# Token operand tiles of the first feed-forward stage: rows 528 columns apart in place of 512

## The chip, the cores and the metric

The kernel runs as one program on one core of one Trainium2 chip. The metric is the device time of one execution in microseconds (us), the median of three runs. TensorE does the matrix products and reads its operands from the on-chip memory SBUF; ScalarE (ACT), VectorE (DVE) and GpSimd (POOL) prepare operands and consume results; the DMA engines move data between SBUF and the chip's main memory, on transfers that SyncE (SP) issues for the most part.

## The reference, cut to what matters

The reference is one encoder layer over 2560 tokens (2048 of a prompt, 512 of a sample) of width 1024: a normalisation, one input projection, neighbourhood attention beside a bidirectional state-space mixer, an output projection, and a feed-forward block. The change touches the first half of the feed-forward block alone:

```python
h2 = rmsnorm(x, norm2_w)
return x + (jax.nn.silu(h2 @ w_gate) * (h2 @ w_up)) @ w_down      # D_MODEL 1024, D_FF 2816
```

## The kernel before, in words

The program is a sequence of stages with a barrier between them: input projection (tiles named `i_...`), attention (`a_...`) and state-space mixer (`s_...`, `c_...`), output projection (`o_...`), first feed-forward stage (`u_...`, function `ffn_up_phase`), second feed-forward stage (`d_...`). In the four projection and feed-forward stages each float32 operand is split into a high and a low part of type fp32r, and a product is three matmuls that accumulate in one bank: high by high, high by low, low by high (`split_products`, lines 65 to 67 of the profile).

**The first feed-forward stage.** Products with `w_gate` and `w_up` are made by a seven-product scheme for two-by-two blocks (Strassen's, in Winograd's form). The output projection has already written the seven token operands to `h_ops`, and seven weight operands per step come from `w_ops` and `w_ffn`. Tokens are worked on in three blocks of 512, 384 and 384 pairs of tokens (`BLOCK_N`). For a block all seven token operands lie in SBUF: `u_h_hi` and `u_h_lo` have the shape [128, 7 slots, 4, 512], that is 28 rows of 512 float32 columns in each partition, and row number 4j + k is the part k (of four parts of 128 of the contraction) of operand j. In the blocks of 384 the first 384 columns of each row are used. Eleven steps ("pairs") per block go over the output features. Each step has 14 products (seven operands by two matrices), each product four parts, each part three matmuls with a row of `u_h_hi` or `u_h_lo` as the moving operand and 128 columns of `u_w_hi` or `u_w_lo` as the stationary one. That makes 14 x 4 x 3 = 168 matmuls per step, 33 steps, 5544 matmuls; every one of the 28 rows is the moving operand of six matmuls in each step, 198 in all.

**What sets the order.** The order is written out by hand. SP loads weights of step g + 1 into the ring of 14 as the products of step g end; ACT makes the high part (line 2310 for weights, 2315 and 2320 for tokens), DVE the low part (2370, 2376, 2382), ten places of the ring ahead; TensorE waits for a counter of finished low parts. Token operands are loaded at the stage's start (line 2282 for operand 0, in four pieces, line 2262 for the other six) and reloaded during the last step of blocks 0 and 1. ACT and DVE also carry the results out of the accumulator `u_acc` (lines 2334 to 2441).

**Where the tiles stand.** In the built program tiles follow each other in SBUF in the order of their declaration, each rounded up to 32 bytes. In bytes of each partition: `u_h_hi` starts at 16512, `u_h_lo` at 73856, `u_w_hi` at 131200, `u_w_lo` at 159872, and all of these are 128 past a multiple of 512. Stage d: `d_hi` 57472 and `d_lo` 98432, also 128 past a multiple of 512, for both operands. Stage o: `o_w_hi` 49856, `o_w_lo` 82624, `o_mix_hi` 123584, `o_mix_lo` 131776, all 192 past a multiple of 512 (and so 64 past one of 128). Stage i: `i_w_hi` 34464 and `i_w_lo` 50848 are 160 past a multiple of 512 (32 past one of 64), `i_h_hi` 116480 and `i_h_lo` 132864 are 256 past it. In all four stages rows and slices follow at multiples of 512 bytes, so these remainders hold for every operand of every matmul of the stage.

Of the kernel before, what the change touches and what calls it, by code (L numbers as in the profile page):

```python
# [5 lines left out]
ALU = mybir.AluOpType  # L6
ACT = mybir.ActivationFunctionType
AX_X = mybir.AxisListType.X
F32 = mybir.dt.float32
F32R = mybir.dt.float32r  # L10
BF16 = mybir.dt.bfloat16

P = 128
# [1201 lines left out]
def ssd_phase(nc, xcT, z_s, pick, mixT, scan):  # L1215
# [14 lines left out]
    GW = GH * HEAD  # L1230
    A_, NB, E_, DT, CD, W_ = (H2 * i for i in range(6))
    KX, KB = D_SSM // P, GROUPS

    with ExitStack() as ctx:
# [33 lines left out]
        with ExitStack() as ctx1:  # L1268
# [71 lines left out]
            with nc.Block() as block:  # L1340
# [19 lines left out]
                def _(dve):  # L1360
                    done = [0]

                    def link(ins):

                        done[0] += 1
                        ins.then_inc(chain, 1)
                        dve.wait_ge(chain, done[0])
# [3 lines left out]
                    def cols(c, d=None):  # L1371
                        a, b = (0, H2) if d is None else (d * HEADS, (d + 1) * HEADS)
                        return tab[:, :, c + a:c + b]
# [32 lines left out]
                    dve.wait_ge(log_made, 1)  # L1406
                    link(dve.scalar_tensor_tensor(cols(NB, 0), half(pf, 0), -1.0, half(na, 0), ALU.mult, ALU.add))
                    link(dve.tensor_tensor(cols(NB, 1), half(px, 1), half(na, 1), ALU.add))
                    link(dve.tensor_copy(half(u, 0), half(pf, 0)))
# [153 lines left out]
        with ExitStack() as ctx2:  # L1563
# [83 lines left out]
            with nc.Block() as block:  # L1647
# [129 lines left out]
                def _(act):  # L1777
                    def decays(i, par, quarters):
                        c = chunk(i, par)
                        act.wait_ge(y_ready[par], i)  # L1780
                        for q in quarters:
# [10 lines left out]
                            for h in range(GH):  # L1792
                                at = NB + d * HEADS + g * GH + h
                                last = act.activation(decay[:, par, q, h], ps_r[q % 2][:, h], ACT.Exp,
# [371 lines left out]
def ffn_up_phase(nc, h_ops, w_ffn, w_ops, hid_ops):  # L2166
    KH = KD // 2
    SLOTS = 7
# [2 lines left out]
    BLOCK_N = (512, 384, 384)  # L2171
    BLOCK_AT = (0, 512, 896)
    NB = 512
    BANK = (0, 1, 2, 3, 0, 2, 3)
    QUARTER = {0: 1, 4: 2, 5: 3}
    SUM = {1: 1, 2: 2, 3: 0, 6: 3}
# [2 lines left out]
    with ExitStack() as ctx:  # L2179
        def sb(name, shape, dt=F32):  # L2180
            return ctx.enter_context(nc.sbuf_tensor("u_" + name, shape, dt))
# [3 lines left out]
        def some(name, n):  # L2185
            return [sem(f"{name}{i}") for i in range(n)]

        h_hi = sb("h_hi", [P, SLOTS, KH, NB], F32R)
        h_lo = sb("h_lo", [P, SLOTS, KH, NB], F32R)
        w_hi = sb("w_hi", [P, RING, KH * P], F32R)  # L2190
        w_lo = sb("w_lo", [P, RING, KH * P], F32R)
        w_raw = sb("w_raw", [P, 2 * len(QUARTER), KH * P])
# [8 lines left out]
        first_loaded = some("first_loaded", KH)  # L2201
        first_hi_done = sem("first_hi_done")
# [47 lines left out]
        @block.sync  # L2250
        def _(sp):
            def load_w(g, n):
                i, j, mat = g % FP, n // 2, n % 2
                if j in QUARTER:
                    src = w_ffn[i, mat, :, QUARTER[j]].rearrange("p k c -> p (k c)")
                else:
                    src = w_ops[i, mat, :, SUM[j]]
                sp.dma_start(weights(n), src).then_inc(w_loaded[n], 16)

            def load_h(b, j):  # L2260
                n = BLOCK_N[b]
                sp.dma_start(h_lo[:, j, :, 0:n].bitcast(F32), h_ops[j, :, :, BLOCK_AT[b]:BLOCK_AT[b] + n]) \
                  .then_inc(h_loaded[j], 16)

            def put(g, j, tile):
                b, i = g // FP, g % FP
                n = BLOCK_N[b]
                return sp.dma_start(hid_ops[j, i, :, BLOCK_AT[b]:BLOCK_AT[b] + n], tile[:, 0:n])

            def store_hid(g, k):  # L2270
                j, c = ((5, C22), (0, C11), (2, C21))[k]
                sp.wait_ge(hid_made, 4 * g + k + 1)
                put(g, j, hid[:, c]).then_inc(hid_stored[c], 16)

            def store_comb(g):
                for k, j in enumerate((3, 4, 1, 6)):
                    sp.wait_ge(comb_made, 4 * g + k + 1)
                    put(g, j, gate[:, k]).then_inc(comb_stored, 16)

            load_w(0, 0)  # L2280
            for k in range(KH):
                sp.dma_start(h_lo[:, 0, k].bitcast(F32), h_ops[0, :, k, 0:NB]).then_inc(first_loaded[k], 16)
                if k == 1:
                    load_w(0, 1)
            for n in range(2, RING):
                if n % 2 == 0:
                    load_h(0, n // 2)
                load_w(0, n)
            for g in range(3 * FP):
                end = g == 3 * FP - 1  # L2290
                for n in range(RING):
                    sp.wait_ge(product_done, RING * g + n + 1)
                    if not end:
                        load_w(g + 1, n)
                    if not end and g % FP == FP - 1 and n % 2:
                        load_h(g // FP + 1, n // 2)
                    if n == 2 and g > 0:
                        store_comb(g - 1)
                    if n in (9, 11, 13):
                        store_hid(g, (n - 9) // 2)  # L2300
            store_comb(3 * FP - 1)
            for c in (C11, C21, C22):
                sp.wait_ge(hid_stored[c], 16 * 3 * FP)
            sp.wait_ge(comb_stored, 64 * 3 * FP)

        @block.scalar
        def _(act):
            def split_w(g, n):
                act.wait_ge(w_loaded[n], 16 * (g + 1))
                act.copy(w_hi[:, n], weights(n)).then_inc(w_hi_done, 1)  # L2310

            def split_h(b, j):
                n = BLOCK_N[b]
                act.wait_ge(h_loaded[j], 16 * (b + (j > 0)))
                act.copy(h_hi[:, j, :, 0:n], h_lo[:, j, :, 0:n].bitcast(F32)).then_inc(h_hi_done, 1)

            def split_first():
                for k in range(KH):
                    act.wait_ge(first_loaded[k], 16)
                    act.copy(h_hi[:, 0, k], h_lo[:, 0, k].bitcast(F32)).then_inc(first_hi_done, 1)  # L2320

            def silu(b, g, c, s):
                n = BLOCK_N[b]
                act.wait_ge(s, g + 1)
                act.activation(gate[:, c, 0:n], gate[:, c, 0:n], ACT.Silu).then_inc(silu_done, 1)  # L2325

            def pair(b, g, new_h, end):
                size = BLOCK_N[b]
                for n in range(RING):
                    j, mat = n // 2, n % 2  # L2330
                    if j == 0:
                        act.wait_ge(product_done, RING * g + n + 1)
                        wait(act, c12_out[mat], g)
                        act.copy(u2[:, mat, 0:size], acc[:, mat, BANK[0], 0:size]).then_inc(p1_out[mat], 1)
                    if n == 7:
                        silu(b, g, C22, c22_out[0])
                    if n == 8:
                        act.wait_ge(product_done, RING * g + n + 1)
                        wait(act, comb_stored, 64 * g)
                        wait(act, hid_made, 4 * g)  # L2340
                        act.activation(gate[:, C11, 0:size], acc[:, 0, BANK[4], 0:size], ACT.Silu).then_inc(c11_out[0], 1)
                    if n == 11:
                        silu(b, g, C21, c21_out[0])
                    if n == 13:
                        silu(b, g, C12, c12_out[0])
                    if n < LAG:
                        split_w(g, n + RING - LAG)
                    elif not end:
                        split_w(g + 1, n - LAG)
                    if new_h:  # L2350
                        for j in reloads(n):
                            split_h(b + 1, j)

            act.preload_act_table(ACT.Silu)
            split_w(0, 0)
            split_first()
            split_w(0, 1)
            for n in range(2, RING - LAG):
                if n % 2 == 0:
                    split_h(0, n // 2)  # L2360
                split_w(0, n)
            for j in range((RING - LAG) // 2, SLOTS):
                split_h(0, j)
            pairs(act, pair)

        @block.vector
        def _(dve):
# [11 lines left out]
            def split_first():  # L2379
                for k in range(KH):  # L2380
                    dve.wait_ge(first_hi_done, k + 1)
                    dve.tensor_tensor(h_lo[:, 0, k], h_lo[:, 0, k].bitcast(F32), h_hi[:, 0, k].bitcast(F32), ALU.subtract) \  # L2382
                       .then_inc(first_lo_done, 1)

            def times_gate(b, g, c, s, k):
# [17 lines left out]
            def evict(b, g, j, mat):  # L2403
                n = BLOCK_N[b]
                out = gate if mat == 0 else hid
                bank = acc[:, mat, BANK[j], 0:n]
                add2, add3 = u2[:, mat, 0:n], u3[:, mat, 0:n]
# [62 lines left out]
        def _(pe):  # L2470
            def product(b, g, n, first):
# [9 lines left out]
                if mat == 0 and (b > 0 or j > 0):  # L2481
                    pe.wait_ge(h_lo_done, SLOTS * b + j)
                out = acc[:, mat, BANK[j], 0:size]
                for k in range(KH):
# [332 lines left out]
```

## Time and profile before

| | |
|---|---|
| runs, median of 3 | 3337.83 us (3317.0, 3337.83, 3339.95) |
| the profiled execution, its own time | 3319.8 us |
| its span, first to last instruction | 3317.7 us |
| mean granted clock of TensorE over the span | 0.965 |
| TensorE matmuls, busy share of the span | 93% |

How to read it: all rows below are of the one profiled execution, and times in them count from its span's start. Matmuls overlap in TensorE's pipeline, so a matmul's own duration (390 ns for 512 columns) is longer than its share of the engine; what a matmul costs is the distance from its start to the next one's start, and the sections below read that distance. The granted clock is 1.00 at 2.4 GHz and 0.50 at 1.2 GHz.

### The profile page before, as it was taken

To read this page: it belongs to the slowest core of one execution; us is meant where nothing else is said; L and a number is where in the kernel's file an instruction comes from. 1 tells how busy PE (TensorE), PEld (TensorE's weight loads), DVE (VectorE), ACT (ScalarE), POOL (GpSimd) and SP (SyncE) were. 2 spreads that over 40 slices of the span, in tenths; PEclk is the share of its full clock that TensorE was granted. 3 is DMA by queue.
4 is the path that set the end of the run, shared out by engine and by line. 5 is a ranking of instruction groups with operands and counts; after the bars stand their busy time and mean duration, and the time that the engine had idled before them with its cause. 6 is when DMAs were issued, how large, how long until landed. Compare 5 with 4: busy or idle time off the path is not lost. (4 is left out here: it accounts for less than half of the span.)

```text
span 3317.7 us, 47134 instructions
## 1 busy us (share of the span) xinstructions
PE 3093.0 (93%) x15816; PEld 2653.9 (80%) x15816; DVE 1930.1 (58%) x2831; ACT 1385.5 (42%) x2631; POOL 617.9 (19%) x587
## 2 busy tenths in 40 slices
PE   7999999995999688879969999999999998999999
PEld 6877877774889656668858888899999997887887
DVE  3346555563667548944455555766676665455655
ACT  3334334342778447732243323433343333334443
POOL 5353535511111056812210000000000000000000
PEclk9999999996999898989989999999999999999999
DMA  8686858677665132356664444655575556666775
GB/s 279 233 282 224 315 200 317 218 264 144 139 142 120 41 91 73 92 198 215 201 231 143 152 143 141 226 174 172 174 243 175 168 176 215 227 218 231 275 249 209
DMA packets 499889, 640.87 MB, mean 193 GB/s; under 512 B 174512, under 2 KB 299872, under 8 KB 495328
## 3 DMA queue, kind: packets, MB, share of 16 engines
q1 hardware_dynamic: 473280, 533.21, 51.3%
q0 software_dynamic: 23600, 100.80, 8.5%
q10 hardware_dynamic: 2880, 5.24, 0.4%
q8 instruction: 69, 1.13, 0.1%
q14 instruction: 60, 0.49, 0.0%
HBM read 461.93 MB, written 177.75 MB: 193 GB/s over the span
## 5 line engine op out<-in xcount | busy, mean ns | idle before, releaser
L65 PE MATMUL u_acc<-u_h_hi,u_w_hi 128*128 128x384 f32 (+1 forms) x1848 | 653.1, 353 | 23.4 <-DVE u_h_lo L2382 20.0
L66 PE MATMUL u_acc<-u_h_lo,u_w_hi 128*128 128x384 f32 (+1 forms) x1848 | 652.6, 353 | 0.0
L67 PE MATMUL u_acc<-u_h_hi,u_w_lo 128*128 128x384 f32 (+1 forms) x1848 | 652.6, 353 | 0.0
L65 PEld LDWEIGHTS u_acc<-u_h_hi,u_w_hi 128*128 128x128 f32 x1848 | 347.8, 188 | 49.3 <-DVE u_w_lo L2370 24.6
L66 PEld LDWEIGHTS u_acc<-u_h_lo,u_w_hi 128*128 128x128 f32 x1848 | 347.8, 188 | 24.4
L67 PEld LDWEIGHTS u_acc<-u_h_hi,u_w_lo 128*128 128x128 f32 x1848 | 347.8, 188 | 24.3
L2626 ACT CAST d_hi<-d_raw 128x896 fp32r<-128x896 f32 (+1 forms) x231 | 224.2, 979 | 280.7 <-DMA d_raw<-hid_ops 151.0
L460 DVE TENSOR_TENSOR i_w_lo<-i_raw,i_w_hi 128x2048 fp32r<-128x2048 f32 x60 | 154.6, 2576 | 299.2 <-ACT i_w_hi L332 299.2
L65 PE MATMUL d_acc<-d_hi 128*128 128x512 f32 x770 | 301.8, 392 | 16.8 <-DVE d_lo L2647 12.6
L2647 DVE TENSOR_TENSOR d_lo<-d_raw,d_hi 128x896 fp32r<-128x896 f32 (+1 forms) x231 | 252.0, 1132 | 111.9 <-ACT d_hi L2626 106.8
L67 PE MATMUL d_acc<-d_hi,d_lo 128*128 128x512 f32 x770 | 301.4, 391 | 0.0
L66 PE MATMUL d_acc<-d_lo,d_hi 128*128 128x512 f32 x770 | 301.3, 391 | 0.0
L65 PE MATMUL i_acc<-i_w_hi,i_h_hi 128*128 128x512 f32 x640 | 257.2, 402 | 12.4 <-DVE i_ev L524 11.9
L66 PE MATMUL i_acc<-i_w_lo,i_h_hi 128*128 128x512 f32 x640 | 255.1, 399 | 0.0
L67 PE MATMUL i_acc<-i_w_hi,i_h_lo 128*128 128x512 f32 x640 | 255.0, 398 | 0.0
L2325 ACT ACTIVATE u_gate<-u_gate 128x384 f32<-128x384 f32 (+1 forms) x99 | 55.6, 562 | 395.2 <-DVE u_gate L2425 202.2
L2370 DVE TENSOR_TENSOR u_w_lo<-u_w_lo,u_w_hi 128x512 fp32r<-128x512 f32 x264 | 180.5, 685 | 49.2 <-ACT u_w_hi L2310 42.2
L65 PEld LDWEIGHTS d_acc<-d_hi 128*128 128x128 f32 x770 | 145.7, 189 | 48.3 <-DVE d_lo L2647 12.9
L332 ACT CAST i_w_hi<-i_raw 128x2048 fp32r<-128x2048 f32 x60 | 114.5, 1908 | 144.1 <-PE i_acc L67 140.0
L2310 ACT CAST u_w_hi<-u_w_lo 128x512 fp32r<-128x512 f32 x264 | 152.6, 616 | 43.3 <-DMA u_w_lo<-w_ops 43.3
L67 PEld LDWEIGHTS d_acc<-d_hi,d_lo 128*128 128x128 f32 x770 | 145.5, 189 | 30.5
L66 PEld LDWEIGHTS d_acc<-d_lo,d_hi 128*128 128x128 f32 x770 | 145.7, 189 | 30.3
(262 smaller groups left out, 5810.4 us busy)
## 6 DMA issues: line engine op xcount, KB each, us to landing
u_w_lo<-w_ops SPq DMA_DIRECT2D x264, 256.0 KB, 2.9
i_raw<-w_in_dram SPq DMA_DIRECT2D x60, 1024.0 KB, 6.9
u_w_raw<-w_ffn_dram SPq DMA_DIRECT2D x198, 256.0 KB, 3.1
d_raw<-wd_ops SPq DMA_DIRECT2D x132, 256.0 KB, 5.5
d_raw<-hid_ops SPq DMA_DIRECT2D x154, 192.0 KB, 6.0
d_raw<-w_down_dram SPq DMA_DIRECT2D x99, 256.0 KB, 5.6
i_ops<-w_ffn_dram POOLq DMA_DIRECT2D x44, 512.0 KB, 6.5
w_ops<-i_ops POOLq DMA_DIRECT2D x22, 1024.0 KB, 6.5
```

What stands on the lines that cost most here:

```text
L65: pe.matmul(out, w_hi, x_hi, start=first, stop=False, skip_group_check=resumed)
L66: pe.matmul(out, w_hi, x_lo, start=False, stop=False, skip_group_check=resumed)
L67: return pe.matmul(out, w_lo, x_hi, start=False, stop=last, skip_group_check=resumed)
L332: act.copy(w_hi[:, par], raw[:, par]).then_inc(slot_hi_done[par], 1)
L460: dve.tensor_tensor(w_lo[:, par], raw[:, par], w_hi[:, par].bitcast(F32), ALU.subtract) \
L2310: act.copy(w_hi[:, n], weights(n)).then_inc(w_hi_done, 1)
L2325: act.activation(gate[:, c, 0:n], gate[:, c, 0:n], ACT.Silu).then_inc(silu_done, 1)
L2370: dve.tensor_tensor(w_lo[:, n], weights(n), w_hi[:, n].bitcast(F32), ALU.subtract) \
L2626: act.copy(hi[:, r, 0:TB + w], raw[:, r, 0:TB + w]).then_inc(hi_done, 1)
L2647: dve.tensor_tensor(lo[:, r, 0:TB + w], raw[:, r, 0:TB + w], hi[:, r, 0:TB + w].bitcast(F32), ALU.subtract) \
```

## The change

Each row of `u_h_hi` and of `u_h_lo` gets 16 unused columns behind its 512, so rows start 528 columns (2112 bytes) apart in place of 512 (2048 bytes). Accesses that took a whole row now name its first 512 columns; no computation, transfer, wait or instruction is added, removed or moved.

```diff
     NB = 512
+    PITCH_H = NB + 16
 ...
-        h_hi = sb("h_hi", [P, SLOTS, KH, NB], F32R)
-        h_lo = sb("h_lo", [P, SLOTS, KH, NB], F32R)
+        h_hi = sb("h_hi", [P, SLOTS, KH, PITCH_H], F32R)
+        h_lo = sb("h_lo", [P, SLOTS, KH, PITCH_H], F32R)
 ...
-                sp.dma_start(h_lo[:, 0, k].bitcast(F32), h_ops[0, :, k, 0:NB]).then_inc(first_loaded[k], 16)
+                sp.dma_start(h_lo[:, 0, k, 0:NB].bitcast(F32), h_ops[0, :, k, 0:NB]).then_inc(first_loaded[k], 16)
 ...
-                    act.copy(h_hi[:, 0, k], h_lo[:, 0, k].bitcast(F32)).then_inc(first_hi_done, 1)
+                    act.copy(h_hi[:, 0, k, 0:NB], h_lo[:, 0, k, 0:NB].bitcast(F32)).then_inc(first_hi_done, 1)
 ...
-                    dve.tensor_tensor(h_lo[:, 0, k], h_lo[:, 0, k].bitcast(F32), h_hi[:, 0, k].bitcast(F32), ALU.subtract) \
+                    dve.tensor_tensor(h_lo[:, 0, k, 0:NB], h_lo[:, 0, k, 0:NB].bitcast(F32), h_hi[:, 0, k, 0:NB].bitcast(F32),
+                                      ALU.subtract) \
                        .then_inc(first_lo_done, 1)
```

The two tiles grow by 7 x 4 x 16 x 4 = 1792 bytes of each partition, so every later tile of the stage moves up: `u_h_lo` to 75648, `u_w_hi` to 134784, `u_w_lo` to 163456. Both weight tiles stay 128 bytes past a multiple of 512. Row r of `u_h_hi` now starts 128 + 64r bytes, row r of `u_h_lo` 384 + 64r bytes past a multiple of 512, so all rows still start at multiples of 64 bytes, the odd ones no longer at multiples of 128. The whole operand of the first block was one run of 2048 columns in each partition and is now four runs of 512. On ACT, at the stage's start, that stands as follows before:

```order
796 L2354 ACT_TABLE_LOAD
797 L2310 CAST u_w_hi<-u_w_raw 128x512
798 L2320 CAST u_h_hi<-u_h_lo 128x512 x4
799 L2310 CAST u_w_hi<-u_w_raw 128x512
800 L2315 CAST u_h_hi<-u_h_lo 128x2048
801 L2310 CAST u_w_hi<-u_w_lo 128x512 x2
```

and with the change:

```order
796 L2355 ACT_TABLE_LOAD
797 L2311 CAST u_w_hi<-u_w_raw 128x512
798 L2321 CAST u_h_hi<-u_h_lo 128x512 x4
799 L2311 CAST u_w_hi<-u_w_raw 128x512
800 L2316 CAST u_h_hi<-u_h_lo 128x4x512
801 L2311 CAST u_w_hi<-u_w_lo 128x512 x2
```

The places are the same; only the shape of the casts of operands 1 to 6 of the first block differs (six on ACT, and the six subtractions on DVE in the same way). In the other two blocks these casts had four runs, of 384 columns, already.

## Rows read from the trace of the kernel before

**Rows 1.** The page: span, and busy time of each engine.

```profile
span 3317.7 us, 47134 instructions
PE 3093.0 (93%) x15816; PEld 2653.9 (80%) x15816; DVE 1930.1 (58%) x2831; ACT 1385.5 (42%) x2631; POOL 617.9 (19%) x587
```

**Rows 2.** TensorE by stretch: length, busy (matmuls), granted clock, DMA share, GB/s.

```profile
54.00:58.00 4.00, 4.00 (x19) 1.00 1.01 360
680.00:718.00 38.00, 38.00 (x164) 1.00 0.60 204
1549.00:1552.00 3.00, 3.00 (x15) 1.00 0.95 292
1696.00:1712.00 16.00, 12.71 (x38) 0.75 1.05 384
1860.00:2122.00 262.00, 262.00 (x1157) 1.00 0.49 159
2140.00:2440.00 300.00, 300.00 (x1732) 1.00 0.58 183
```

**Rows 3.** Group by shape, 1690 to 2770 us: busy us, mean ns | idle before.

```profile
L65 PE MATMUL u_acc<-u_h_hi,u_w_hi 128*128 128x512 f32 x616 | 241.6, 392 | 23.4 <-DVE u_h_lo L2382 20.0 <-DVE u_w_lo L2370 3.1 <-issue 0.3
```

**Rows 4.** Timeline of TensorE, stage u, first block: start us, duration us, instruction.

```profile
1859.82 0.39 PE L65 MATMUL u_acc<-u_h_hi,u_w_hi 128*128 128x512 f32 x1
...
1862.54 0.39 PE L65 MATMUL u_acc<-u_h_hi,u_w_hi 128*128 128x512 f32 x1
```

**Rows 5.** Timeline of TensorE, stage u, second block.

```profile
2299.80 0.33 PE L65 MATMUL u_acc<-u_h_hi,u_w_hi 128*128 128x384 f32 x1
...
2302.40 0.33 PE L65 MATMUL u_acc<-u_h_hi,u_w_hi 128*128 128x384 f32 x1
```

**Rows 6.** Timeline of TensorE, stages o and d.

```profile
1549.54 0.39 PE L65 MATMUL o_acc<-o_w_hi,o_mix_hi 128*128 128x512 f32 x1
...
1551.58 0.39 PE L65 MATMUL o_acc<-o_w_hi,o_mix_hi 128*128 128x512 f32 x1
...
3050.08 0.39 PE L65 MATMUL d_acc<-d_hi 128*128 128x512 f32 x1
...
3052.80 0.39 PE L65 MATMUL d_acc<-d_hi 128*128 128x512 f32 x1
```

**Rows 7.** Timeline of TensorE, stage i: token tile moving, then weight tile moving.

```profile
54.95 0.39 PE L65 MATMUL i_acc<-i_h_hi,i_w_hi 128*128 128x512 f32 x1
...
57.05 0.39 PE L65 MATMUL i_acc<-i_h_hi,i_w_hi 128*128 128x512 f32 x1
...
688.09 0.39 PE L65 MATMUL i_acc<-i_w_hi,i_h_hi 128*128 128x512 f32 x1
...
690.20 0.40 PE L65 MATMUL i_acc<-i_w_hi,i_h_hi 128*128 128x512 f32 x1
```

**Rows 8.** Groups by shape, ACT and DVE on the token tiles: busy us, mean ns.

```profile
L2376 DVE TENSOR_TENSOR u_h_lo<-u_h_lo,u_h_hi 128x1536 fp32r<-128x1536 f32 x14 | 24.4, 1754 | 2.6 <-ACT u_h_hi L2315 2.6
...
L2315 ACT CAST u_h_hi<-u_h_lo 128x1536 fp32r<-128x1536 f32 x14 | 20.7, 1481 | 13.1 <-DMA u_h_lo<-h_ops 13.1
...
L2376 DVE TENSOR_TENSOR u_h_lo<-u_h_lo,u_h_hi 128x2048 fp32r<-128x2048 f32 x6 | 13.8, 2292 | 8.2 <-ACT u_h_hi L2315 8.2
...
L2315 ACT CAST u_h_hi<-u_h_lo 128x2048 fp32r<-128x2048 f32 x6 | 11.5, 1910 | 9.7 <-DMA u_h_lo<-h_ops 9.7
...
L2382 DVE TENSOR_TENSOR u_h_lo<-u_h_lo,u_h_hi 128x512 fp32r<-128x512 f32 x4 | 2.7, 692 | 1.5 <-ACT u_h_hi L2320 1.4
L2320 ACT CAST u_h_hi<-u_h_lo 128x512 fp32r<-128x512 f32 x4 | 2.5, 619 | 1.7 <-DMA u_h_lo<-h_ops 1.5
```

**Rows 9.** Timeline of the stage's start, TensorE and DVE (idle before <-releaser).

```profile
1707.19 0.57 PE L65 MATMUL u_acc<-u_h_hi,u_w_hi 128*128 128x512 f32 x1 [3.14 <-DVE u_w_lo L2370]
...
1712.38 2.29 DVE L2376 TENSOR_TENSOR u_h_lo<-u_h_lo,u_h_hi 128x2048 fp32r<-128x2048 f32 x1 [0.58 <-ACT u_h_hi L2315]
...
1716.44 2.29 DVE L2376 TENSOR_TENSOR u_h_lo<-u_h_lo,u_h_hi 128x2048 fp32r<-128x2048 f32 x1 [0.57 <-ACT u_h_hi L2315]
```

## The prediction, made before the result was known

> **What bounds the kernel now.** The page's first part comes first: TensorE is busy for 93% of the span, DVE for 58%, ACT for 42% [rows 1]. Then the stretches that belong to the stage of the change [rows 2]: from 1860 to 2122 us and from 2140 to 2440 us TensorE is busy every microsecond, at the full granted clock, 2.4 GHz. The one stretch that is different is the stage's start, 1696 to 1712 us, with 12.71 us of matmul in 16, a granted clock of 0.75 and a DMA share of 1.05. The groups by shape say how much TensorE waits in the stage: the first matmul line stood idle for 23.4 us before its matmuls of 512 columns, 20.0 of them before the stage's very first one [rows 3], 3.14 before operand 1 [rows 9]. So the stage, some 1068 us, is a row of 5544 matmuls without gaps, and what counts is the distance from one matmul's start to the next.
>
> That distance is read from the timeline. In the first block 12 matmuls lie between 1859.82 and 1862.54, 226.7 ns each [rows 4]; in the second, 15 lie between 2299.80 and 2302.40, 173.3 ns each [rows 5]. At 2.4 GHz, one column per clock, 512 columns are 213.3 ns and 384 columns 160.0 ns. Both distances are 13.3 ns longer than that, so there is a fixed part per matmul, whatever its length. Stages o and d show the same: nine matmuls in 2.04 us and twelve in 2.72 us, 226.7 ns [rows 6]. Stage i does not: nine matmuls take 2.10 us with the token tile as the moving operand and 2.11 us with the weight tile, 233.3 and 234.4 ns [rows 7], at a granted clock of 1.00 too [rows 2]. So a matmul of the same shape can cost up to 7.8 ns more or less in this kernel, and stage i is the one in which an operand starts 32 bytes past a multiple of 64 and in which moving and stationary operand have different remainders by 512 (160 and 256).
>
> **The change, part by part.** No instruction, wait or transfer is added, removed or moved on any queue, SP's and POOL's included. Four things could change.
>
> *The matmuls.* After the change rows start at multiples of 64 bytes, half of them no longer at multiples of 128. Stage o has all its operands 64 bytes past a multiple of 128 and runs at 226.7 ns like stages u and d, which have theirs at multiples of 128 [rows 4, 6]. So a start at 64 past 128 costs nothing by itself, and I take 0 ns for the matmuls. The row's length in use is unchanged, 512 or 384 columns in one run. The bounds: on the slow side stage i's excess, 234.4 - 226.7 = 7.8 ns (unrounded) for each of 5544, 43 us; on the fast side the whole fixed part, 13.3 ns for each, 74 us. Both ends rest on something that is not shown for this change; the row nearest to it is stage o's, at the middle. A rule is to be weighed here. By the Trainium skill (SBUF — State Buffer, Door 1: The DMA port swizzle, the note on cachelines) SBUF is read in lines of 16 bytes, and each step to a new line costs something. By that rule this term is 0 as well, as 2112 is a whole number of such lines, but 32 bytes past 64 would be harmless in the same way, and stage i is slower; so the rows do not bear out that this line is the only size that matters, and I do not lean on it.
>
> *ACT and DVE.* Twelve instructions, six on each, go from one run of 2048 to four of 512 columns. The price of a broken run is seen in the blocks of 384. ACT takes 619 ns for 512 columns and 1910 for 2048 [rows 8], so 0.840 ns a column, and 1536 columns in one run would be 619 + 1024 x 0.840 = 1480 ns; four runs of 384 take 1481. DVE: 692 and 2292 give 1.042 ns a column and 1759 ns, against 1754 measured. So the price lies between -5 and +1 ns for one instruction. Only operand 1's pair lies on the path at the start (TensorE waits 3.14 us there); for the rest TensorE is the later one. I take 0; the bounds are under 0.02 us.
>
> *The token loads.* Seven operands of a megabyte come in at the stage's start, with the DMA engines saturated (share 1.05, 384 GB/s) [rows 2]. A row was 2048 bytes on the side of main memory before and stays so; only the place in SBUF differs. If the pieces went slower, operand 1 would come later, and TensorE's 3.14 us would grow. The low parts of operands follow each other at 1712.38 and 1716.44 [rows 9], 4.06 us apart, and TensorE needs 2 x 12 x 0.2267 = 5.44 us for one operand. So loads up to 34% slower would cost only operand 1's share, 0.34 x 4.06 = 1.4 us. That is the upper bound; the lower one is minus the 3.14 us of wait. The reloads at a block's end are hidden: in the second block the matmuls of 384 columns run without a gap [rows 2]. I take 0: the packets keep their length.
>
> *The tiles behind.* The weight tiles, `u_gate` and `u_hid` move by 3584 bytes and keep their remainders by 512. Nothing, for the same reason as the matmuls.
>
> The sum is 0 us on the profiled execution's 3319.8 us (span 3317.7 and 2.1 us around it). The three runs shown have a median of 3337.8, 18 us above that execution; two lie at 3338 to 3340 and one at 3317, so the kernel has a spread of 0.7% of its own. The forecast for the median is 3338 us.
>
> **The rivals.**
>
> *Slower: moving and stationary operand must match.* Before the change both operands have the same remainder by 512 in stages u, o and d (128, 192 and 128), and these stages are the ones that run at 226.7 ns; in stage i they differ, and it is slower [rows 4, 6, 7]. If what counts is that the two agree, the change breaks it. Row r of the high tile then agrees with the weights for r = 0, 8, 16, 24 and of the low tile for r = 4, 12, 20. A row of the high tile is read by 132 matmuls, one of the low tile by 66: 4 x 132 + 3 x 66 = 726 still agree, 4818 do not, at 7.8 ns each 37.6 us. The time would be 3375 us, 1.1% slower. It decides from 7 ns per matmul up; below that it would be lost within 1%. For it: stage i is the only stage that is slower and the only one whose remainders differ. Against it: the starts 32 past 64 explain stage i just as well, and that is the simpler condition, on one operand instead of a pair.
>
> *Half as bad: a start off 128 bytes costs something when the other operand is on it.* Stage o has both off it, so this mixture is not in the trace. 14 of 28 rows, 2772 matmuls, 21.6 us: 3359 us, 0.65% slower, which counts as no change.
>
> *Faster: the fixed part is a clash of equal starts.* Rows of 2048 bytes put every moving operand at the same remainder as the weights that are being loaded meanwhile. If the 13.3 ns come from that, 4818 matmuls lose them: 64 us, 3274 us, 1.9% faster. For it: the 13.3 ns stand in all three stages with equal remainders. Against it: the one stage with other remainders has more on top, not less [rows 7]. The Trainium skill (TensorE: Matmul & The Clock Gate, Back-to-back issue gap) gives N / 2.4 + 2.5 ns for the distance of warm matmuls, so 215.8 ns for 512 columns; if the change reached that, it would give 10.9 x 4818 = 53 us as an estimate. No fp32r matmul in this trace gets there. The same skill (SBUF — State Buffer, Who interferes with whom) says that TensorE never waits on another user of SBUF, which speaks against this rival; the even 226.7 and 173.3 ns beside busy ACT, DVE and DMA engines agree.
>
> *The change does not reach the chip* cannot be: the shapes of the casts have changed in the built program.
>
> **How the numbers follow.** No effect 0.80, mismatch of operands 0.07, half the rows 0.05, clash removed 0.08. One per cent is about what a measurement of this kernel can tell from no change, as unchanged runs differ by 0.7%. The case without effect gives a median between 3312 and 3346 (the lowest and highest run, a little widened). The range goes from 3312 to 3362, which takes in the half-rows case and so some 0.83; the mismatch and the clash are left out. Faster by over 1%: 0.08 from the clash and 0.01 for chance, 0.09. Slower by over 1%: 0.07 and 0.01, 0.08. The same: 0.83.
>
> **What would show it.** If I am right, the timeline of the changed kernel has 226.7 and 173.3 ns between matmul starts again, all through the stage. The mismatch would show as 234 and 181 ns on all but a few rows, the half-rows case as the two values by turns, three matmuls of each; the clash as 213 to 216 and 160 to 163 ns. Slower loads would show as more than 3.14 us of wait before operand 1 alone; casts as other means than 1910 and 2292 ns. I am wrong if the distance moves in either direction, or if a gap appears in the second block's matmuls where now there is none.

## The result and the profile after

The changed kernel takes 3345.65 us (median of 18 runs, 3331.85 to 3355.82), the kernel before 3328.85 us in 18 runs of the same kind (3315.59 to 3339.95). The ratio is 1.0052, with a 95% interval from 1.0036 to 1.0068. So it is slower by half a per cent, some 17 us: under the one per cent that was called no change beforehand, inside the range, and not nothing.

The profiled execution of the changed kernel has this span. It is 36.0 us longer than that of [rows 1].

```profile
span 3353.7 us, 47134 instructions
```

Half of the 36 us lies in the stage of the change. The first row below is the first matmul line of stage u in the kernel before, from the view of one tile (duration min/median/max in ns, first and last start in us):

```profile
L65 PE MATMUL u_acc<-u_h_hi,u_w_hi x1848: 333/334/763, 1696.2 to 2763.1; 128*128 128x384 f32 x123, 128*128 128x512 f32 x62
```

and the second the same line after:

```profile
L65 PE MATMUL u_acc<-u_h_hi,u_w_hi x1848: 332/340/766, 1714.3 to 2799.4; 128*128 128x384 f32 x123, 128*128 128x512 f32 x62
```

From first to last start this is 1066.9 us before and 1085.1 after: 18.2 us. The other half was there before the stage began, as 1714.3 against 1696.2 shows. The mixer stages, where nothing was changed, account for most of that. The stretch view has for them, before (length, then busy time of PE, PEld, DVE, ACT and POOL, granted clock, DMA share, GB/s):

```profile
1124.00:1435.00 311.00, 236.59 (x1427) 170.00 (x1428) 220.06 (x318) 182.21 (x632) 177.20 (x163) 0.88 0.30 87
```

and after, the same 1427 matmuls in 14 us more at a lower clock:

```profile
1129.00:1454.00 325.00, 250.52 (x1427) 179.87 (x1428) 211.49 (x319) 182.51 (x633) 171.72 (x163) 0.84 0.29 84
```

That part is the scatter of a single execution: in the ten traces of this study the stretch from the last matmul of stage i to the first of stage o, which no run changes, takes 651.8 us at a mean granted clock of 0.90 and up to 670.6 us at 0.87. The 18.2 us of stage u agree with the difference of the medians, 16.8 us. Inside stage u TensorE is still busy all the time at the full clock, but fewer matmuls fit into the same stretch, 1133 in place of 1157 and 1692 in place of 1732 [rows 2]:

```profile
1860.00:2122.00 262.00, 262.00 (x1133) 1.00 0.46 142
2140.00:2440.00 300.00, 300.00 (x1692) 1.00 0.58 179
```

The timeline of TensorE gives the distance. Twelve matmuls (four rows) lie between the first two starts, 24 between the second two:

```profile
1989.94 0.39 PE L65 MATMUL u_acc<-u_h_hi,u_w_hi 128*128 128x512 f32 x1
...
1992.72 0.39 PE L65 MATMUL u_acc<-u_h_hi,u_w_hi 128*128 128x512 f32 x1
...
2300.18 0.34 PE L65 MATMUL u_acc<-u_h_hi,u_w_hi 128*128 128x384 f32 x1
...
2304.41 0.34 PE L65 MATMUL u_acc<-u_h_hi,u_w_hi 128*128 128x384 f32 x1
```

2.78 us by 12 is 231.7 ns in place of 226.7 [rows 4], and 4.23 us by 24 is 176.2 in place of 173.3 [rows 5]. Over the blocks, the first step of the first one left out (it holds the waits at the stage's start), the starts give 231.67 and 176.11 ns. The distances repeat every four rows, that is every 256 bytes of offset: the three matmuls of rows 0, 1, 2 and 3 take 690, 698, 697 and 695 ns in the first block (680 before) and 523, 531, 522 and 537 ns in the others (520 before), and rows 4 to 7 the same again. 1848 x 5.0 + 3696 x 2.8 ns is 19.6 us; the first step, waits included, was about a microsecond shorter than this would make it, hence 18.2.

What was forecast at nothing beside the matmuls did stay at nothing. The lines show the groups by shape of the six broken casts and subtractions, and from the timeline the wait before operand 1:

```profile
L2377 DVE TENSOR_TENSOR u_h_lo<-u_h_lo,u_h_hi 128x2048 fp32r<-128x2048 f32 x6 | 13.8, 2293 | 7.2 <-ACT u_h_hi L2316 7.2
L2316 ACT CAST u_h_hi<-u_h_lo 128x2048 fp32r<-128x2048 f32 x6 | 11.4, 1908 | 8.7 <-DMA u_h_lo<-h_ops 8.7
...
1724.86 0.50 PE L65 MATMUL u_acc<-u_h_hi,u_w_hi 128*128 128x512 f32 x1 [2.50 <-DVE u_w_lo L2371]
```

2293 and 1908 ns answer to 2292 and 1910 [rows 8], 2.50 us of wait to 3.14 [rows 9].

### The profile page after: what moved, and what is told of

Its sections match the earlier page's. It is cut to its first block and busy times, and to the rows that moved or that the text cites. A ratio compares the mean times of both kernels' runs of the same rounds, so it can differ in the third digit from the quotient of the medians.

```text
span 3353.7 us, 47134 instructions
## 1 busy us (share of the span) xinstructions
PE 3127.0 (93%) x15816; PEld 2675.3 (80%) x15816; DVE 1922.9 (57%) x2831; ACT 1385.5 (41%) x2631; POOL 605.0 (18%) x587
## 5 line engine op out<-in xcount | busy, mean ns | idle before, releaser
L65 PE MATMUL u_acc<-u_h_hi,u_w_hi 128*128 128x384 f32 (+1 forms) x1848 | 659.4, 357 | 22.4 <-DVE u_h_lo L2383 19.9
L66 PE MATMUL u_acc<-u_h_lo,u_w_hi 128*128 128x384 f32 (+1 forms) x1848 | 663.8, 359 | 0.0
L67 PE MATMUL u_acc<-u_h_hi,u_w_lo 128*128 128x384 f32 (+1 forms) x1848 | 658.2, 356 | 0.0
L65 PEld LDWEIGHTS u_acc<-u_h_hi,u_w_hi 128*128 128x128 f32 x1848 | 347.6, 188 | 51.3 <-DVE u_w_lo L2371 23.1
L67 PEld LDWEIGHTS u_acc<-u_h_hi,u_w_lo 128*128 128x128 f32 x1848 | 349.4, 189 | 26.5
L65 PE MATMUL d_acc<-d_hi 128*128 128x512 f32 x770 | 301.6, 392 | 17.0 <-DVE d_lo L2649 12.8
L67 PE MATMUL d_acc<-d_hi,d_lo 128*128 128x512 f32 x770 | 301.1, 391 | 0.0
L65 PE MATMUL i_acc<-i_w_hi,i_h_hi 128*128 128x512 f32 x640 | 257.0, 402 | 13.7 <-DVE i_ev L524 13.7
L67 PE MATMUL i_acc<-i_w_hi,i_h_lo 128*128 128x512 f32 x640 | 255.2, 399 | 0.0
L65 PEld LDWEIGHTS d_acc<-d_hi 128*128 128x128 f32 x770 | 145.6, 189 | 48.6 <-DVE d_lo L2649 13.1
L67 PEld LDWEIGHTS d_acc<-d_hi,d_lo 128*128 128x128 f32 x770 | 145.5, 189 | 30.4
```

The source lines that it names most:

```text
L65: pe.matmul(out, w_hi, x_hi, start=first, stop=False, skip_group_check=resumed)
L66: pe.matmul(out, w_hi, x_lo, start=False, stop=False, skip_group_check=resumed)
L67: return pe.matmul(out, w_lo, x_hi, start=False, stop=last, skip_group_check=resumed)
```

## The experiments

Three theories. **A**: a matmul's distance depends on the offset, by 256 bytes, between its moving row and the stationary slices. **B**: it depends on the step from one row's remainder to the next one's; a constant offset is free. **C**: the pad itself costs, by way of other engines. In stage u of the kernel before all rows and slices stand 128 bytes past a multiple of 256, so offset and step are both 0. Offsets below are moving minus stationary start, by 256. Only e5 was timed in several executions; every other experiment is one profiled execution, and the stage's own length (first to last matmul start, all three lines) and its distances are what is compared, since whole runs scatter by 0.7%. In the traces these scatter far less: stage u, left alone in e5, took 1067.6 us there against 1067.3 in the kernel before. Distances "over the block" are means from the first start to the last, for the first block from its second step on.

**e1, pads per operand.** The four rows of an operand stay together; each operand stands 32 bytes further than the one before.

```diff
-        h_hi = sb("h_hi", [P, SLOTS, KH, NB], F32R)
+        h_hi = sb("h_hi", [P, SLOTS, KH * NB + 8], F32R)      # h_lo likewise; a gap of 32 bytes behind each tile
```

> Kernel before with 8 unused columns (32 bytes) behind each operand of four rows, not behind each row: the four rows of operand j all stand 32j bytes past the weights' remainder by 256 (0, 32, 64, ... 192). Theory A (what counts is how far the moving row stands from the stationary slice, by 256 bytes): operand 0 at 226.7 ns per matmul, each other operand at a distance of its own that holds for its inner rows too, 231 to 236 ns; the stage from first to last matmul start takes 1080 to 1095 us in place of 1067. Theory B (what costs is the step from one row's remainder to the next one's, a constant offset is free): inner rows k = 1 and 2 of all seven operands at 226.7 ns, only the rows at an operand's edge longer; the stage takes 1070 to 1075 us. Theory C (any pad behind the rows costs, by way of ACT, DVE or DMA): all rows longer alike, operand 0 too.

The timeline, where each row is the first matmul of an operand in one step of the first block, 24 matmuls apart; the last row opens the next step:

```profile
1904.17 0.39 PE L65 MATMUL u_acc<-u_h_hi,u_w_hi 128*128 128x512 f32 x1
...
1909.63 0.40 PE L65 MATMUL u_acc<-u_h_hi,u_w_hi 128*128 128x512 f32 x1
...
1915.24 0.40 PE L65 MATMUL u_acc<-u_h_hi,u_w_hi 128*128 128x512 f32 x1
...
1920.74 0.40 PE L65 MATMUL u_acc<-u_h_hi,u_w_hi 128*128 128x512 f32 x1
...
1926.35 0.40 PE L65 MATMUL u_acc<-u_h_hi,u_w_hi 128*128 128x512 f32 x1
...
1931.95 0.40 PE L65 MATMUL u_acc<-u_h_hi,u_w_hi 128*128 128x512 f32 x1
...
1937.57 0.40 PE L65 MATMUL u_acc<-u_h_hi,u_w_hi 128*128 128x512 f32 x1
...
1943.17 0.39 PE L65 MATMUL u_acc<-u_h_hi,u_w_hi 128*128 128x512 f32 x1
```

Operand 0 takes 5.46 us, 227.5 ns a matmul; operand 2 (offset 64) 5.50 us, 229; the others 5.60 to 5.62, 233 to 234. The inner rows have these values too (offset 128: 233.3), so a step is not needed: theory B alone is out, and C with it, as operand 0 stays at its old pace. Operand 2 came out below A's 231 to 236. In the blocks of 384 offsets of 0, 32 and 64 give 173.3 to 173.5 ns, 96 to 160 give 176.0 to 176.6, and 192 gives 174.8. The stage takes 1081.3 us, in A's interval. A had not foreseen that some offsets cost nothing at 384 columns.

**e2, e7, e8, one constant offset each.** Only the weight tiles move, and with them the tiles declared behind; rows, pitch and instructions are those of the kernel before.

```diff
+        gap = sb("gap", [P, 16])                               # e2: 64 bytes; e7: 32 columns; e8: 48
         w_hi = sb("w_hi", [P, RING, KH * P], F32R)
```

> Kernel before with rows 512 columns apart, and 64 unused bytes ahead of the weight tiles: every row stands 128, every stationary slice 192 past a multiple of 256. Theory A: all 5544 matmuls longer, by 4 to 8 ns, the stage 1085 to 1105 us. Theory B: no step anywhere, 226.7 and 173.3 ns, the stage 1067 us. Theory C: the rows are not padded, 1067 us.

> Kernel before with 128 unused bytes ahead of the weight tiles, as e2 with another offset: all rows at 128, all slices at 0 past a multiple of 256, no step anywhere. If a constant offset decides by itself, the values of e1's operand 4 (offset 128): 233.2 ns in the first block, 175.9 in the others, the stage 1089 us. If e1's operand 4 was slow in the blocks of 384 only because its neighbours have other offsets (the step between rows, theory B in part): 173.3 there, the stage 1079 us.

> The same with 192 bytes: moving rows 64 bytes past the slices' remainder by 256. If a constant offset decides by itself, the values of e1's operand 2 (offset 64): 228.9 ns in the first block, 173.3 in the others, the stage 1071 us. If neighbours matter, something else in the first block, between 226.7 and 233.5.

Timelines, twelve matmuls of the first block, then 18 (e2, e8) or 15 (e7) of the third. e2, offset 192:

```profile
2000.03 0.40 PE L65 MATMUL u_acc<-u_h_hi,u_w_hi 128*128 128x512 f32 x1
...
2002.83 0.40 PE L65 MATMUL u_acc<-u_h_hi,u_w_hi 128*128 128x512 f32 x1
...
2499.74 0.34 PE L65 MATMUL u_acc<-u_h_hi,u_w_hi 128*128 128x384 f32 x1
...
2502.86 0.34 PE L65 MATMUL u_acc<-u_h_hi,u_w_hi 128*128 128x384 f32 x1
```

e7, offset 128:

```profile
1999.97 0.39 PE L65 MATMUL u_acc<-u_h_hi,u_w_hi 128*128 128x512 f32 x1
...
2002.77 0.39 PE L65 MATMUL u_acc<-u_h_hi,u_w_hi 128*128 128x512 f32 x1
...
2500.09 0.34 PE L65 MATMUL u_acc<-u_h_hi,u_w_hi 128*128 128x384 f32 x1
...
2502.73 0.34 PE L65 MATMUL u_acc<-u_h_hi,u_w_hi 128*128 128x384 f32 x1
```

e8, offset 64:

```profile
1999.87 0.39 PE L65 MATMUL u_acc<-u_h_hi,u_w_hi 128*128 128x512 f32 x1
...
2002.62 0.39 PE L65 MATMUL u_acc<-u_h_hi,u_w_hi 128*128 128x512 f32 x1
...
2499.85 0.34 PE L65 MATMUL u_acc<-u_h_hi,u_w_hi 128*128 128x384 f32 x1
...
2502.97 0.34 PE L65 MATMUL u_acc<-u_h_hi,u_w_hi 128*128 128x384 f32 x1
```

| constant offset | 512 columns, ns | 384 columns, ns | stage, us |
|---|---|---|---|
| 0 (before) | 226.7 | 173.3 | 1067.3 |
| 64 (e8) | 228.9 | 173.3 | 1071.5 |
| 128 (e7) | 233.3 | 176.0 | 1089.3 |
| 192 (e2) | 233.3 | 173.3 | 1078.3 |

(Over the blocks.) With nothing changed but the place of the weight tiles and those behind, the stage is 4 to 22 us longer. e7 and e8 came out as theory A had read them off e1 (1089 and 1071 us forecast); e2 came out below A's 1085 to 1105 us, because its offset costs nothing at 384 columns. So offset matters by itself, and its price depends on the row's length. It is the offset and not the place of either operand: e1 moves the rows and leaves the remainders of all other tiles as they were, e7 and e8 move the weights, and offsets of 64 and 128 have the same price both ways. But these prices do not add up to the change: rows 0 to 3 go through all four offsets, and the mean of the table is 230.6 and 174.0 ns, where 231.7 and 176.1 were measured.

Nor is a price that of a single matmul. In e7 every matmul of the third block has the same offset, and yet one in five takes about 182 ns and the other four 173 to 176; products go by threes, so the long one falls on another line each time (here behind L65, then behind L67):

```profile
2500.61 0.34 PE L65 MATMUL u_acc<-u_h_hi,u_w_hi 128*128 128x384 f32 x1
2500.80 0.34 PE L66 MATMUL u_acc<-u_h_lo,u_w_hi 128*128 128x384 f32 x1
...
2501.49 0.34 PE L67 MATMUL u_acc<-u_h_hi,u_w_lo 128*128 128x384 f32 x1
2501.68 0.34 PE L65 MATMUL u_acc<-u_h_hi,u_w_hi 128*128 128x384 f32 x1
```

In its first block 229 and 238 ns alternate. So a distance hangs on more than the matmul's own offset, and only means over many matmuls can be compared.

**e3, e4, e6, pitch against step.** With blocks of 448, 448 and 384 there is room for more pad. e3 pads rows of 448 by 16 columns, e4 by 64; e6 is e3 with the four slices of a weight operand stepping along with the rows.

```diff
-    BLOCK_N = (512, 384, 384)
-    NB = 512
+    BLOCK_N = (448, 448, 384)
+    NB = 448
+    PITCH_H = 464                                              # e4: 512
...
-        w_hi = sb("w_hi", [P, RING, KH * P], F32R)
+        w_hi = sb("w_hi", [P, RING, KH, P + 16], F32R)         # e6 only, w_lo likewise
```

> Blocks of 448, 448 and 384 pairs of tokens in place of 512, 384, 384 (the same columns in all), rows of 448 columns with 16 unused ones behind each, so rows step by 64 bytes as in the change, in another pitch (1856 bytes). Without the step 448 columns would take 448 / 2.4 + 13.3 = 200.0 ns. Theories A and B: 203 to 206 ns on the mean in the first two blocks and 176 in the third, the pattern of the change with its period of four rows; the stage 1080 to 1090 us. Theory C: the same.

> The same blocks of 448, 448, 384, rows of 448 columns with 64 unused ones behind each (256 bytes), so every row keeps the remainder by 256 although it is padded. Theories A and B: 200.0 ns in the first two blocks and 173.3 in the third, the stage 1067 us. Theory C (the pad itself): slower than 1067 by some 15 us, as the change.

> As e3 (blocks of 448, 448, 384, rows 464 columns apart), and the four slices of each weight operand 144 columns apart in place of 128, so the slice for row 4j + k steps by 64 bytes with k as the row does: each row again meets a slice of its own remainder by 256, though both change from row to row. Theory A: third block back at 173.3 ns in place of 176.1, the first two at the 202.5 of e4; ACT's and DVE's weight splits cost some ns more and stay hidden. Theory B (the step itself costs): 176 ns in the third block as in e3.

Third block, 24 matmuls between the two starts of each. e3:

```profile
2600.01 0.34 PE L65 MATMUL u_acc<-u_h_hi,u_w_hi 128*128 128x384 f32 x1
...
2604.24 0.34 PE L65 MATMUL u_acc<-u_h_hi,u_w_hi 128*128 128x384 f32 x1
```

e4:

```profile
2600.02 0.33 PE L65 MATMUL u_acc<-u_h_hi,u_w_hi 128*128 128x384 f32 x1
...
2604.18 0.33 PE L65 MATMUL u_acc<-u_h_hi,u_w_hi 128*128 128x384 f32 x1
```

e6:

```profile
2599.96 0.33 PE L65 MATMUL u_acc<-u_h_hi,u_w_hi 128*128 128x384 f32 x1
...
2604.16 0.33 PE L65 MATMUL u_acc<-u_h_hi,u_w_hi 128*128 128x384 f32 x1
```

4.23, 4.16 and 4.20 us, which is 176.2, 173.3 and 175.0 ns a matmul. In e4 the rows of this block stand 2048 bytes apart with 128 unused columns behind each, exactly as in the kernel before, so its 173.3 ns tests nothing new; beside it e3 has fewer unused columns, 80, and pays the price of the change. The remainder counts, not the pad, and this too speaks against C. With matched slices (e6) 1.7 of the 2.8 ns stay. Theory A alone would have had 173.3 there, and B 176. So steps cost something even where each row meets a slice of its own remainder; rows and slices both step in e6, and which of the two costs is not told apart. In the first two blocks the forecasts of 200.0 ns (e4) and 203 to 206 (e3) were wrong, and e4's stage with them, 1077.2 us for 1067: 448 columns take 202.7 ns without step or offset (e4), 16.0 above 448 / 2.4 and not 13.3, and 202.2 with them (e3, e6). There a step of 64 bytes costs nothing, and the stage of e3 (1080.7 us) is longer than that of e4 by its third block alone.

**e5, the other direction.** If remainders are the cause, stage i, which has them unequal [rows 7], can be cured.

```diff
         eps = sb("eps", [P, 1])
+        gap_1 = sb("gap_1", [P, 24])
         raw = sb("raw", [P, 2, 2 * KD * P])
...
         x_rstd = sb("x_rstd", [P, TT])
+        gap_2 = sb("gap_2", [P, 40])
         h_f = sb("h_f", [P, KD, TB])
```

> Kernel before, stage u untouched; in stage i 96 unused bytes ahead of the raw weight tile and 160 ahead of the token tiles, so that weight and token tiles of stage i all start at multiples of 256 bytes (before: 160 and 0 past one). Theory A (the offset of moving row to stationary slice by 256 bytes): stage i's matmuls fall from 233 to 234 ns to 226.7, 2896 matmuls x 7 ns = 20 us less on the time, ratio 0.994; stage u at 226.7 and 173.3 as before. Its rival (stage i is slow for another reason, traffic of POOL's transfers or the stage's tiles as such): 233 to 234 ns stay, ratio 1.000.

Timeline of stage i, twelve matmuls with the weight tile moving:

```profile
688.27 0.39 PE L65 MATMUL i_acc<-i_w_hi,i_h_hi 128*128 128x512 f32 x1
...
690.99 0.39 PE L65 MATMUL i_acc<-i_w_hi,i_h_hi 128*128 128x512 f32 x1
```

2.72 us, 226.7 ns in place of 234.4. The kernel takes 3316.39 us (median of 12 runs) against 3335.43 for 17 of the kernel before beside it, ratio 0.9941, interval 0.9918 to 0.9963: 19 us, near the 20 that 2896 matmuls at 7 ns should give. In the profiles stage i takes 752.5 us from first to last matmul start, against 765.6 in the kernel before and 762.7 to 776.4 in all nine traces without the cure. The weight tiles of stage i now stand 256 and its token tiles 0 past a multiple of 512, so equality by 256 is enough. 256 bytes of padding in each partition, in another stage, make the fastest kernel of this study, faster than before, and so than the changed one.

## Why the prediction was right in its range and wrong in its main term

*What bounds the stage*: right. Stage u is a gapless row of matmuls, so every nanosecond of distance shows in the time, and 18.2 us in the stage became 16.8 us in the median.

*The matmuls, 0 us*: this step failed. It read that stage o, with all operands 64 bytes past a multiple of 128, runs at 226.7 ns, and took from it that "a start at 64 past 128 costs nothing by itself". That sentence is true of the start alone and was the wrong question: in stage o moving and stationary operands have equal remainders, and all rows the same one. The change makes offsets and steps, which no stage of the trace had at multiples of 64. Measured: +5.0 ns at 512 columns, +2.8 at 384, where the prediction's own sign of being wrong was that the distance moves. By the table of constant offsets, 3.9 and 0.7 ns of that would be offset (7.2 + 2.5 us), and the remainder, near 10 us, would go to the steps. That split supposes that the two add, which is not shown. At 384 columns the size in e6 fits it (1.7 ns by steps alone, where 2.1 are left over), but the rows do not: row 2, at the one offset that costs 8 ns per row when constant, takes 522 ns, and rows 1 and 3, whose offsets cost nothing when constant, 531 and 537. At 512 columns steps without offset were not tried. What is shown is that the place of the rows costs 19.6 us in the distances; how much of it is offset and how much step stays open.

*ACT, DVE, loads, tiles behind, 0 us each*: right, with the durations shown above. The wait before operand 1 became shorter by 0.6 us, not longer.

*The rival of mismatched operands* named the condition that matters, equal remainders of moving and stationary operand, though not all of it: row 0, which agrees, pays too, 690 ns for 680. It had the period wrong, 512 bytes for 256 (rows r and r + 4, and e5), and the price: one flat value, stage i's 7.8 ns, for 4818 matmuls, 37.6 us, where the price runs from 0 to 6.7 ns with offset and length. It also lost to "the starts 32 past 64 explain stage i just as well"; e5 settled stage i by making the remainders equal, though that also removed the start at 32 past 64, and e2, e7 and e8 show the offset without any such start.

*The half-rows rival* came within some 4 us (21.6 against 18.2 us) by another way: no row pays nothing while another pays 7.8 ns, as 690, 698, 697, 695 show.

*The clash of equal starts*, the faster rival, is refuted in its direction: at 512 and 384 columns no offset beats equal remainders, and none went below 13.3 ns above the columns; at 448 rows with offsets and steps gained 0.4 ns. The Trainium skill (TensorE: Matmul & The Clock Gate, Step-by-step: what each phase is for) says that loading the next weights does not take read bandwidth from the running matmul. e7 shows that the running matmul does depend on where the weights stand: with the weight tiles 128 bytes further on, matmuls of 512 columns were 6.7 ns longer. Whether read bandwidth is the means is not shown.

*The range* held 3345.65, and "within 1%" was right, but the closeness is partly luck. The forecast of 3338 was 7.7 us off where the cost was 16.8, because its base, the median of three runs, lay 9.0 us above that of 18 runs (3328.85). From that base even the part of the range without any effect, 3312 to 3346, holds the result, so the median could not have refuted "no effect"; the distances did. The half-rows case, which widened the range, had about the right size without the right mechanism; the mismatch, nearest in mechanism, lay outside at 3375.

What stays open is the mechanism: by what way the place of one operand comes to matter to the other, with a period of 256 bytes, why offset 192 costs 174.8 ns at 384 columns between other offsets (e1) and 173.3 alone (e2), and why 448 columns have a larger fixed part. The two cases of offset 192 differ by more than their neighbours: by 512 bytes e2 has high and low rows both at 448, e1 high rows at 192 and low rows at 448.

## What to carry to other kernels

Where fp32r matmuls of 384 or 512 columns run without gaps, as here, keep moving rows and stationary slices at the same remainder by 256 bytes, and keep that remainder from one matmul to the next: row pitches in multiples of 256 bytes. At 448 columns neither gained anything, so another length is to be measured first. Look where small constants ahead of a large tile have pushed its start. Read the distance of matmul starts in every stage of the same shape; a stage that is a few nanoseconds slower than its siblings is a finding, and here it was worth as much as the change, 19 against 17 us. An argument of the form "this place is harmless, stage o has it too" must check that stage o has the same relation between operands, and not only the same place.

## What the runs showed of the hardware

- The distance of fp32r matmuls at the full granted clock depends on where their operands stand: 226.7 to 233.3 ns for 512 columns and 173.3 to 176.0 ns for 384 by the constant offset alone (e2, e7, e8).
- The pattern has a period of 256 bytes: rows r and r + 4 of the changed kernel have the same distances, though their remainders by 512 differ, and stage i runs at 226.7 ns with its operands 256 apart by 512 (e5).
- A step of 64 bytes between consecutive rows, with slices that follow, costs 1.7 ns on the mean at 384 columns and nothing at 448 (e6).
- At one constant offset the distances can run in a cycle that is not that of the products: 229 and 238 ns by turns at 512 columns, one of about 182 ns in five at 384 (e7).
- 448 columns take 202.7 ns where 512 and 384 would let one expect 200.0 (e4).
